# Gathered odd outputs in four places, sums and norms at the turns of the stages moved, an attention slot elsewhere

**Profiler page.** How to read it: one execution, slowest core, us unless ns; L and a number is a source line. 1 busy time by engine, 2 the same in 40 slices (tenths; PEclk the granted TensorE clock), 3 DMA queues, 4 the chain that set the end, 5 groups by cost and what they waited for, 6 DMA issues and landing times.

```text
span 3244.8 us, 49905 instructions; the slowest of 8 cores (3226.6 to 3244.8 us)
## 1 busy us (share of the span) xinstructions
PE 3124.5 (96%) x17404; PEld 1534.7 (47%) x17404; DVE 1387.1 (43%) x2390; ACT 1156.1 (36%) x2267; POOL 403.0 (12%) x437
## 2 busy tenths in 40 slices
PE   7899999899999999999999897999999999999998
PEld 4455565344444444444444554444444444444446
DVE  7644445687323223222324986566323223223222
ACT  4565566445223222321321334555213222222311
POOL 2111110000111111211210110000001111100100
PEclk9999999899999999999999999999999999999999
DMA  8566777634951201102133676685701101101100
GB/s 188 156 160 166 198 192 211 181 140 163 207 117 46 59 27 53 52 27 65 39 81 139 137 160 149 132 208 157 191 1 53 50 3 52 53 1 53 53 27 27
DMA packets 116802, 338.56 MB, mean 104 GB/s; under 512 B 32928, under 2 KB 47264, under 8 KB 109392
## 3 DMA queue, kind: packets, MB, share of 16 engines
q1 hardware_dynamic: 93520, 228.00, 21.7%
q0 software_dynamic: 23040, 107.36, 18.1%
HBM read 250.59 MB, written 125.63 MB: 116 GB/s over the span
## 4 chain that ended last, share of the span: by engine, by line
PE 86%; DVE 6%; ACT 2%; DMA 2%; issue 2%; SPq 2%; DVEq 0%; ACTq 0%
PE ps L757 78%; PE ps L909 2%; SPq L323 2%; PE ps L1052 1%; DMA gy<-gys 1%; ACT sq L1171 1%; PE ps L730 1%; PE ps L818 1%; PE ps L968 1%; DVE xn L1533 1%; DVE cst L1909 1%; DVE cp0a L1920 0%; PE ps L934 0%; PE ps L839 0%; DMA xA<-scr_res 0%
## 5 line engine op out<-in xcount | busy, mean ns | idle before, releaser
L757 PE MATMUL ps<-xn,wgu 128*128 128x512 bf16 x5632 | 1225.4, 379 | 3.4 <-DVE xn L1533 2.9
L757 PEld LDWEIGHTS ps<-xn,wgu 128*128 128x128 bf16 x5632 | 551.4, 98 | 671.0 <-issue 8.6
L1959 DVE TENSOR_TENSOR hid<-scr,ps 128x512 bf16<-128x512 f32 x352 | 242.1, 688 | 914.7 <-PE ps L757 559.7
L1445 ACT ACTIVATE scr<-ps 128x512 f32<-128x512 f32 x352 | 210.2, 597 | 1048.0 <-PE ps L757 1047.7
L757 PE MATMUL ps<-hid,wdn 128*128 128x512 bf16 x2640 | 572.6, 379 | 0.0
L757 PEld LDWEIGHTS ps<-hid,wdn 128*128 128x128 bf16 x2640 | 258.2, 98 | 311.0
L1542 DVE TENSOR_TENSOR xB<-xB,ps 128x512 f32<-128x512 f32 x160 | 108.0, 687 | 328.6 <-PE ps L757 326.3
L757 PE MATMUL ps<-cm,xn 128*128 128x512 bf16 x1024 | 237.5, 390 | 11.4 <-DVE xn L1533 6.8
L757 PE MATMUL ps<-cpt,cvw 128*128 128x512 bf16 x1024 | 229.3, 383 | 4.0 <-ACT cpt L1414 4.0
L757 PE MATMUL ps<-xn,l_wi 128*128 128x512 bf16 x832 | 187.3, 383 | 5.2 <-DVE xn L1533 4.1
L749 POOL TENSOR_TENSOR rstd<-rstd,sq 128x512 f32<-128x512 f32 x140 | 161.8, 1156 | 105.6 <-ACT sq L1171 97.5
(11 more groups left out here) (283 smaller groups left out, 2913.6 us busy)
## 6 DMA issues: line engine op xcount, KB each, us to landing
scr_res<-xB SPq DMA_DIRECT2D x68, 512.0 KB, 4.7
xA<-scr_res SPq DMA_DIRECT2D x52, 512.0 KB, 6.7
xB<-scr_res SPq DMA_DIRECT2D x52, 512.0 KB, 6.5
wgu<-ffn_gu POOLq DMA_DIRECT2D x22, 1024.0 KB, 15.4
scr_res<-xA SPq DMA_DIRECT2D x36, 512.0 KB, 2.9
xA<-x SPq DMA_DIRECT2D x32, 512.0 KB, 14.2
xB<-x SPq DMA_DIRECT2D x32, 512.0 KB, 10.9
scr_res<-xC POOLq DMA_DIRECT2D x32, 512.0 KB, 8.0
```

Of the source, the lines that this page charges most:

```text
L757: i = pe.matmul(pb, lhs(k), rhs(k), start=k == 0, stop=k == n - 1)
L1445: a.activation(self.scr[:, hc % 2, :], self.bank_of(("ga", li, u, hc)), AF.Silu).then_inc(A.up(("ev", "ga", li, u, hc)))
L1959: v.tensor_tensor(self.hid[:, hc, :], self.scr[:, hc % 2, :], self.bank_of(("up", li, u, hc)), ALU.mult).then_inc(V.up(("hid", li, u, hc)))
```

**Old kernel.**

| | us |
|---|---|
| median of 3 runs | 3242.52 (3239.17 to 3787.06) |
| the profiled execution's own time | 3246.36 |
| its span, core 0, the slowest | 3244.8 |
| spans of cores 1 to 7 | 3230.6, 3239.0, 3228.6, 3226.6, 3237.9, 3236.2, 3226.9 |
| PE busy | 3124.5 (96%) |
| DVE, ACT, POOL busy | 1387.1, 1156.1, 403.0 |
| mean granted clock of PE, core 0 | 0.984 of full speed |

**Computes.**

```python
for i in range(DEPTH):                                  # 2 layers
    hn = rmsnorm(x, norm)
    if i % 2 == 0:                                      # even layer
        a_u, a_v, b_a, b_g = split(hn @ e_w_in)         # 4 x 512 columns
        out_a = gmlp_spatial_gate(gelu(a_u), gelu(a_v)) # layernorm, masked 128 x 128 mixing
        out_b = silu(layernorm(conv31(b_a * sigmoid(b_g))))
        mix = concat([out_a, out_b]) @ e_w_out
    else:                                               # odd layer
        y = s5_layer(hn @ o_w_in, ...)                  # complex diagonal state space, scan over time
        o = gelu(y) @ o_w_out                           # 512 -> 2048
        mix = o[..., :1024] * sigmoid(o[..., 1024:])
    x = x + mix
    x = x + cross_attention(rmsnorm(x), rmsnorm(mem), wq, wk, wv, wo)   # 4 heads of 256
    x = x + (silu(rmsnorm(x) @ wg) * (rmsnorm(x) @ wu)) @ wd            # hidden 2816
return rmsnorm(x, final_norm)
```

**Change tried.**

- **Gathers.** `gy` becomes four buffers: at 144 KB (tiles 0, 2, 5, 7), at 194 in `sq` (1, 3), at 186 in `xn` (4), at 52 in `u16` (6). SP's gather of tile i no longer waits for the product of tile i-1 but for what last used its place.
- **Sums and norms.** In C0 step 0 is no longer `late`; DVE's wait for `zt` moves from the second residual to the last. In C1 the norm for F1's tile 0 is made in step 6 and not in step 7, and the first gate and up groups of F1 go ahead of the last outputs, as in layer 0. The sums for C1's tiles 0 and 1 keep to banks 0 to 3, and C1's norm of tile 1 goes piece by piece between the last gate products.
- **Slot.** C1's tile 6 lies in a new slot `xF` at 116 KB; F1's tile 0 is then loaded in step 5 into `xA`. POOL loads pieces 1 and 2 of `wgu1` ahead of 9 and 10, which wait for tile 6's store.
- **Second tile.** The gates of block 1 go ahead of the layer norm's SiLUs on ACT and, on DVE, ahead of the memory norm of layer 1; the memory norm of layer 0 goes ahead of block 0. `memp` lies at 170 KB in `xB`, so the load of x into `xB` waits for its store, and the gathers of `bs` don't. The turns of sizes 2, 4, 8 and 16 stand together behind the statistics.
- **Start.** POOL's third block of conv taps waits for the first tile's norm and stands behind two weight loads.
- **Small.** In tile 4 the reload of `memn` stands behind two stores; `cpt1` moves by 1 KB.

```diff
     if ps == "C1":
-        return (0, 1, 3)[i % 3]
+        return (0, 1, 3, 0, 1, 3, 5, 1)[i]
...
-            self.gy = at("gy", [128, 4, 4, 128], BF16, 144)
+            gy = [at("gy%d" % k, [128, 4, 4, 128], BF16, (144, 194, 186, 52)[k]) for k in range(4)]
+            self.gy = [gy[k] for k in (0, 1, 0, 1, 2, 0, 3, 0)]
...
-            self.memp = at("memp", [128, 8, MEM], BF16, 56)
+            self.memp = at("memp", [128, 8, MEM], BF16, 170)
...
                     sp.dma_start(out=self.memn_d, in_=self.memp[:]).then_inc(self.memn_out.up("all", 16), 16)
+                    sp.wait_ge(self.memn_out.s, self.memn_out["all"])
                     self.load_x(sp, "R0", 0, None)
                 sp.wait_ge(A.s, A["silu", i - 1, 15])
-                if i == 1:
-                    sp.wait_ge(self.memn_out.s, self.memn_out["all"])
...
-            if u + 3 < NT:
+            if u < 3:
                 self.load_x(sp, "C1", u + 3, ("C1", u))
-            elif u >= 6:
-                self.load_x(sp, "F1", u - 6, ("C1", u))
+            elif u == 3:
+                sp.wait_ge(P.s, P["gg", NT - 1, 7])
+                self.load_x(sp, "C1", 6, None)
+            elif u == 4:
+                self.load_x(sp, "C1", 7, ("C1", 4))
+            elif u == 5:
+                self.load_x(sp, "F1", 0, ("C1", 3))
+            elif u == 7:
+                self.load_x(sp, "F1", 1, ("C1", 7))
...
             sp.wait_ge(A.s, A["ev", "y", i, 3])
-            if i > 0:
-                sp.wait_ge(P.s, P["gg", i - 1, 7])
-            self.unshuffle(sp, self.gy, self.gys, self.gy_in, i)
+            if i == 1:
+                sp.wait_ge(P.s, P["sqr", "L1", NT - 1, 7])
+            elif i == 4:
+                sp.wait_ge(P.s, P["u", 5, 3])
+            elif i == 6:
+                sp.wait_ge(self.ush_in[7 % 3].s, self.ush_in[7 % 3][7])
+            elif i in (2, 3, 5, 7):
+                sp.wait_ge(P.s, P["gg", {2: 0, 3: 1, 5: 2, 7: 5}[i], 7])
+            self.unshuffle(sp, self.gy[i], self.gys, self.gy_in, i)
...
-        g.tensor_tensor(*self.taps(2)).then_inc(G.up(("conv", 2)))
         for seg in (2, 3):
             g.dma_start(out=self.l0_wi[:, seg], in_=d["l0_w_in"][:, seg - 2]).then_inc(self.wi_in[seg].up("all", 16), 16)
+        g.wait_ge(V.s, V["xn", "L0", 0, 7])
+        g.tensor_tensor(*self.taps(2)).then_inc(G.up(("conv", 2)))
...
-        for n, k in enumerate((0, 3, 4, 5, 6, 7, 8, 9, 10, 1, 2)):
+        for n, k in enumerate((0, 3, 4, 5, 6, 7, 8, 1, 2, 9, 10)):
...
+            if k == 9:
+                for c in range(4):
+                    g.wait_ge(self.xst[5][c].s, self.xst[5][c]["C1", 6])
...
-        return ("F%d" % li, 0) if u == (6 if li == 0 else 7) else None
+        return ("F%d" % li, 0) if u == 6 else None
...
-        late = u + 1 == NT or (li, u) == (0, 0)
+        late = u + 1 == NT
...
-        if (li, u) == (0, NT - 1):
-            self.pe_gate_hc(pe, 0, 0, 0)
+        if u == NT - 1:
+            self.pe_gate_hc(pe, li, 0, 0)
...
-                self.pe_sums(pe, ("C1", i - 5), range(8))
+                self.pe_sums(pe, ("C1", i - 5), range(8), LOW)
...
         self.act_sig(a, i, 0)
         self.act_kv(a, i, "a")
+        if i == 1:
+            self.act_sig(a, i, 1)
         if i > 0:
             self.act_ln(a, i - 1)
-        for fc in range(1, 4):
+        for fc in range(2 if i == 1 else 1, 4):
             self.act_sig(a, i, fc)
...
+        if i == 1:
+            self.dve_memory(v, 0)
         if i > 0:
             self.dve_hg(v, i, 0)
             self.dve_ln(v, i - 1)
+            if i == 1:
+                self.dve_hg(v, i, 1)
+                self.dve_memory(v, 1)
             for k in range(4):
                 self.dve_lnz(v, i - 1, k)
-            if i == 1:
-                self.dve_memory(v)
-            for fc in range(1, 4):
+            for fc in range(2 if i == 1 else 1, 4):
                 self.dve_hg(v, i, fc)
-        if i == 1:
-            for n in (4, 8):
-                self.turn(v, self.rotq(0), self.rotq(1), n)
...
         if i == 0:
             self.turn(v, self.cosT, self.sinT, 4)
-            self.dve_turns(v)
         if i == 1:
-            self.turn(v, self.rotq(0), self.rotq(1), 16)
+            for n in (2, 4, 8, 16):
+                self.turn(v, self.rotq(0), self.rotq(1), n)
...
         if i == 0:
-            self.turn(v, self.rotq(0), self.rotq(1), 2)
+            self.dve_turns(v)
...
-            if li == 0 and u == 0 and dc == 1:
+            if li == 0 and u == 0 and dc == 7:
                 v.wait_ge(self.zt_in.s, self.zt_in["all"])
...
                 for dc in range(8):
                     self.dve_glu(v, i - 1, dc)
-                self.dve_norm(v, ("C1", 1), ("s", 1, 0, 3, 1))
+                    self.dve_norm(v, ("C1", 1), ("s", 1, 0, 3, 1), (dc,))
```

More of the change, by code:

```diff
@@ L169, in build @@
             self.ca = []
-            for li, (o, pt, q) in enumerate(((88, 141, 137), (0, 132, 148))):
+            for li, (o, pt, q) in enumerate(((88, 141, 137), (0, 133, 148))):
                 self.ca.append((at("cm%d" % li, [128, 4, 8, 256], BF16, o), at("cvw%d" % li, [128, 8, 1024], BF16, o + 16),
@@ L236, in build @@
             self.G = self.sig("pool_out")
-            self.xin = [[self.sig("x_in%d%d" % (s, c)) for c in range(4)] for s in range(5)]
-            self.xst = [[self.sig("x_st%d%d" % (s, c)) for c in range(4)] for s in range(5)]
+            self.xin = [[self.sig("x_in%d%d" % (s, c)) for c in range(4)] for s in range(6)]
+            self.xst = [[self.sig("x_st%d%d" % (s, c)) for c in range(4)] for s in range(6)]
             self.rst = [self.sig("r_st%d" % c) for c in range(4)]
@@ L393, in sync @@
                     sp.dma_start(out=self.s5c_d, in_=self.s5c[:]).then_inc(self.s5c_out.up("all", 16), 16)
-                    sp.wait_ge(self.s5c_out.s, self.s5c_out["all"])
-                    sp.dma_start(out=self.memn[1][:], in_=self.memn_d).then_inc(self.memn_in.up("all", 16), 16)
                 for w in FOLDS.get(i, ()):
@@ L398, in sync @@
                         self.store_fold(sp, FOLD_AT[i, w])
+                if i == 4:
+                    sp.wait_ge(self.s5c_out.s, self.s5c_out["all"])
+                    sp.dma_start(out=self.memn[1][:], in_=self.memn_d).then_inc(self.memn_in.up("all", 16), 16)
             if i > 1:
@@ L493, in sync_odd @@
             if i + 1 == NT:
+                sp.wait_ge(P.s, P["gg", i - 1, 7])
                 self.load_x(sp, "C1", 2, None)
@@ L524, in gpsimd @@
                 g.wait_ge(A.s, A["silu", 0, 15])
-                g.wait_ge(self.memn_out.s, self.memn_out["all"])
+                g.wait_ge(P.s, P[("mrms",)])
                 self.unshuffle(g, self.bs, self.bsh, self.bsb_in, 0, (2, 3))
@@ L1411, in act_turn @@
             a.wait_ge(P.s, P["y", NT - 1, 3])
+            a.wait_ge(self.gy_in.s, self.gy_in[NT - 1])
         elif u > 0 and b == 0:
@@ L1425, in act_cross @@
                 self.act_turn(a, li, u, b)
-        if (li, u) == (0, NT - 1):
-            self.act_silu(a, 0, 0, 0)
+        if u == NT - 1:
+            self.act_silu(a, li, 0, 0)
         for b in range(4):
@@ L1521, in chain, with dve_norm @@
         v.wait_ge(V.s, V.n)
-    def dve_norm(self, v, key, free):
+    def dve_norm(self, v, key, free, dcs=ALL):
         P, V, A = self.P, self.V, self.A
@@ L1531, in dve_norm @@
             v.wait_ge(P.s, P[free])
-        for dc in range(8):
+        for dc in dcs:
             v.scalar_tensor_tensor(self.xn[:, dc, :], self.x[s][:, dc, :], self.gv[:, gc + dc:gc + dc + 1], self.rstd[:],
@@ L1624, in dve_setup, with dve_memory @@
         self.turn(v, self.cosT, self.sinT, 2)
-    def dve_memory(self, v):
+    def dve_memory(self, v, li):
         V, A = self.V, self.A
-        v.wait_ge(A.s, A["mrstd"])
-        for li in range(2):
-            for dc in range(8):
-                v.scalar_tensor_tensor((self.memp if li else self.memn[0])[:, dc, :], self.memT[:, dc, :], self.gv[:, G_MEM + 8 * li + dc:G_MEM + 8 * li + dc + 1],
-                                       self.mrs[:], ALU.mult, ALU.mult).then_inc(V.up(("memn", li)))
+        if li == 0:
+            v.wait_ge(A.s, A["mrstd"])
+        for dc in range(8):
+            v.scalar_tensor_tensor((self.memp if li else self.memn[0])[:, dc, :], self.memT[:, dc, :], self.gv[:, G_MEM + 8 * li + dc:G_MEM + 8 * li + dc + 1],
+                                   self.mrs[:], ALU.mult, ALU.mult).then_inc(V.up(("memn", li)))
     def dve_blocks(self, v):
@@ L1936, in dve_cross @@
         nxt = self.cross_next(li, u)
-        late = u + 1 == NT or (li, u) == (0, 0)
+        late = u + 1 == NT
         if (li, u) == (0, NT - 1):
             v.wait_ge(self.kt_out.s, self.kt_out["all"])
-            self.dve_hid(v, 0, 0, 0)
+        if u == NT - 1:
+            self.dve_hid(v, li, 0, 0)
         for dc in range(8):
```

10 lines of the change are left out of this document (5 added, 5 removed).

**Estimate beforehand.** TensorE, 96% busy, was taken as the bound, with only its idle and low-clock time to win. Terms 1.5 + 6.5 + 10 + 19 + 8 = 45 us gave 3198 us; 8-in-10 range 3170 to 3230.

**Outcome.** The edit saved 1.3% of the run time.

The changed kernel takes **3203.09 us** (median of 4 runs, 3199.81 to 3410.86) beside 3242.78 for the kernel before. The ratio is **0.9874, 95% interval 0.986 to 0.9887**: a real gain of 1.3%, within the 2% that were called no change. Runs in which the cores of one die were slowed by a low clock are left out of every ratio and every list of times here, which leaves 3199.81, 3200.14 and 3206.04 us of the changed kernel. The slowest core's span falls from 3244.8 to 3198.0 us, 46.8 less; the mean over the eight cores falls by 43.0. Core 0, whose rows are shown, was the slowest before and falls by 56.7 (3244.8 to 3188.1), so its rows show more than the mean.

The account below looks back on a forecast made before the run.

Parts of the forecast that it names:

- Start: Before the first convolution: moved conv taps speed the first norms and two weight loads; gain 1.5 us, bounds 0 and 3.5.
- Second tile: Block 1's gate product goes earlier, shortening TensorE's 7.69 us stop and removing a 2.36 us wait; gain 6.5 us, bounds 2 and 9.
- What is late next is VectorE: Second tile: VectorE's turns, residuals and normalizations put tile 3's norm at about 131 us; TensorE loses some 2.5 us.
- small edits: Memory reload behind two fold stores, scratch moved by 1 KB, first turn waiting for the seventh gather: hidden, no gain.
- Attention: Layer 0's attention start: earlier sums and norm, later table wait; TensorE's wait and slow scores go; gain 10 us, bounds 5 and 14.5.
- Odd layer: Earlier gathers 10, last GELUs 3.6, norms between gate products 2.6, slow clock 3: gain 19 us, bounds 10 and 33.
- the sign by which the prediction called itself wrong: Odd layer: gathers start back to back behind spreads with TensorE waiting for gy as before, or low-clock rows stay as many.
- With four places in turn a gather starts when the GELUs are done: Odd layer: gathers start half a round earlier, four VectorE rounds take 111 us; 10 us taken as gain.
- first rival: Odd layer: SyncE is full, so gathers come no sooner; that layer gives 3 to 8 us, total 3220; chance 0.22.
- the bank wait: Odd layer: the 6.43 us before tile 0's sums go but count nothing, as VectorE bounds the next product.
- Passage: Layer 1's attention to feed-forward: tile 0 prepared sooner, waits and slow matmuls go; gain 8 us, bounds 4 and 11.
- second rival: Low clock goes with the waits nearly everywhere and the slowest core draws level: gain 67 us, 3175; chance 0.18.

Follow-up runs that it names:

- tile2_more: Changed kernel with block 1's sigmoid and product ahead of the LayerNorm chain in the third tile too, first turn moved into VectorE's idle time: 3193.54 us.
- attention0_only: Kernel before with only the first step of layer 0's attention changed (sums, norm, wait for the cleared table): ratio 0.9965.
- reload_back: Changed kernel with the reload of layer 1's normalized memory and its wait ahead of tile 5's fold stores again: middle 3203.0 us, ratio 0.9843.
- tile2_only: Kernel before with only the start, second-tile and memory-reload edits: ratio 0.9926 beside the slower group of the kernel before.
- spread_split: Changed kernel with the last eight of each u spread's sixteen transfers issued by GpSimd instead of SyncE, from the fourth tile on: 3195.96 us.
- odd_gathers: Kernel before with only the four places for the odd layer's gathered outputs and their SyncE waits: ratio 0.9953.
- split_no_ends: Changed kernel with half the spread on GpSimd, but first two attention tiles' sums in all eight banks and second norm in one piece again: ratio 0.9811.
- odd_ends: Kernel before with only the odd layer's first two attention tiles' sums in four low banks and second norm piece by piece: ratio 1.002.

**Why the prediction was right, and where not.**

The time was forecast within 5 us (3198 against 3203.1), and 43.0 of the 45 us are there as a mean. Part of that is luck: the first half of layer 0 gave 2.3 of its 8 us, and 2.4 us that were not forecast came in the passage, and 2.4 more, half of them given back later, from an edit priced at nothing. Of the five terms, attention and passage were right for the reasons given, the start is too small to be seen, the odd layer was right in sum only, and the second tile failed.

- **Start**, forecast 1.5, measured on core 0 58.93 - 57.36 = 1.6 us at the first convolution, as a mean 0.8 (59.6 to 58.8). That is not clear of chance: the nine profiles with the new start average 59.2 there, the five with the old one 59.4. The wait ahead of it was to fall to about 2 us and is 3.24 (3.50 before). What was forecast for VectorE is in the rows: the norms take 5.39 us in one piece. The moved taps now take 5.64 us on GpSimd instead of 2.16, and VectorE's pair beside them 3.93 instead of 2.62. This agrees with the Trainium skill (SBUF — State Buffer, Who interferes with whom), by which a VectorE instruction with two SBUF inputs contends with a GpSimd instruction that reads SBUF; the loss is mostly GpSimd's, not VectorE's as the prediction had it, and neither is awaited.
- **Second tile**, forecast 6.5 with 2 as the low end: **failed**, with 2.3 left for it and the start together. Start and second tile together gave 8.8 us on core 0 up to 136.20, as worked out (norm at 131, measured 128.73; gates' end at about 136). On the mean it was 5.3. The step that failed is "What is late next is VectorE": it stopped at the norm. TensorE, 9 us ahead, ran into the next product of the same kind, on a chain that had moved up by 6.4 only, and the clock fell behind it. 2.1 us were left as a mean over the cores at the end of that tile. tile2_more, which lifts that wait and moves one turn, brings 7.2.
- **The small edits**, forecast 0: the reload behind the fold stores gave some 2.3 us in layer 0, most of it given back in the attention (next item). I had looked for what the edit delays and not for what had stood behind the wait that it moves.
- **Attention**, forecast 10, measured 11.6 (11.2 alone). Of this, 1.3 are given back in the steps behind, in waits of 1 to 2 us on squares, but not in attention0_only nor in reload_back (166.0 in both) and not in tile2_only (166.8, before 166.6): it comes only where this edit and the reload's stand together.
- **Odd layer**, forecast 19, measured 17.4, but by another sum. The waits on gathered outputs were to fall below 4 us and are 10.7 as a mean (11.9 before, first matmuls alone); the rounds were to take 111 us and take 116.8. This is the sign by which the prediction called itself wrong: gathers back to back behind spreads, and TensorE waiting for `gy` as before. Forecast and missed is "With four places in turn a gather starts when the GELUs are done": it is the first rival's mechanism, the spread that stands ahead on SyncE, for four gathers of eight, and the slow landing beside the stores behind it. The rival's time, 3 to 8 us for the layer, did not come. That 111 was the right bound for VectorE is shown by spread_split (110.6). The part that is missing there came back in the tail, 14.2 us where 3.6 + 2.6 were counted. The largest piece lies behind ScalarE's wait of 10.65 us for gather 6, of which the prediction saw only TensorE's 3.61: 5.9 us by the waits of odd_gathers. That the bank wait counts nothing was right twice, but for the reason given (the next product is bound by VectorE) only in split_no_ends; in odd_ends the gather of i=5 took the time back.
- **Passage**, forecast 8, measured 10.4 (11.0 alone), inside the bounds: both waits and nearly all slow matmuls went, while 2.4 us had been left in. The prediction's own terms, 6.0 + 6.0 less 1.21 and 1.2, make 9.6; the 8 took 1.6 off without a reason. The slower rival did not show.
- **The clock**: time at 1.2 GHz fell from 82.0 to 48.9 us as a mean over the cores. It fell where waits went and rose from 0 to 4.7 where the third tile's new stop stands, so the second rival (3175, nearly all of it gone) did not come true. On core 0 of the kernel after, each of the seven stretches at 1.2 GHz ahead of the span's end begins in a stop of TensorE of 1.9 to 7.3 us or within 1 us behind it. This agrees with the Trainium skill (TensorE: Matmul & The Clock Gate, What's actually happening), by which the throttled state is the default and activity releases it. Not every fall needs a long stop: in the kernel before one begins at 2051.2, behind 32 transposes, a stop of 0.56 us and single matmuls 0.29 us apart.

**What to carry to other kernels.**

A wait that vanishes from an engine's list is no gain until the next thing that it meets is known: follow the engine to the next wait of every chain that was not moved, and compare how far each chain has come forward. Where one buffer is replaced by several, look for the producer that waits to overwrite the source, too; here the larger part of the time lay behind it, and not in the consumer's own waits. And an issue queue is part of the price: here a gather of 16 issues behind a spread of 16 issues starts 6 to 7 us late, and splitting the spread over two engines took 6.2 us off the four rounds (116.8 to 110.6), from which the extra buffers had taken 3.1. Last, rows of one core, and of the slowest above all, can show a gain that the mean over the cores does not.

**What was not expected of the hardware.**

On the chips of the experiments, the kernel before and the kernels with one part of the change alone showed two groups of times some 20 us apart. Four of their five profiles have two neighbouring cores at a granted clock of 0.81 for 157 to 163 us, neither of the two levels that the prediction took to be all there are, with TensorE busy nearly all the while. Here core 0 of odd_gathers:

```profile
107.00:269.00 162.00, 159.60 (x920) 86.77 (x932) 74.06 (x151) 81.67 (x165) 20.83 (x25) 0.81 0.61 152
```

It began at 106 to 107 us in three of them and at 2017 us in tile2_only. It is in none of the eight profiles of the changed kernel and of those built on it, and the times of each of these kernels lie within some 8 us, in one group. What sets it off was not found: tile2_only has the new second tile and shows it in the odd layer.
